# Expert rows added straight into the output, bf16 slot tables and one down-bias product instead of one per expert

## What was changed

- The scatter adds into the output tensor itself. `acc_scratch` and its dump rows are gone: empty slots now carry a row number beyond the bounds, as in the gather. The copy at the end is gone. The four copies of x2 are issued by ScalarE's queue late in the second expert, after the bias has been added into x2.
- The down bias is no longer a pair of matmuls per expert. A token by expert table of gates (`gtab`) is transposed (`gturn`) and multiplied by the whole `b_down` in four pairs of float32 matmuls inside the second expert's gate/up products; VectorE adds each pair into x2.
- `slot_is`, `row_at` and `gate_at` are bf16. Row numbers are two bf16 parts (row within a tile of 128, and the tile's offset), gates three, summed by VectorE after the matmul.
- The logits of tiles 0 and 1 stand between the transposes of `hf`. Two weight tiles instead of three are split before the first rows arrive (`EARLY`); the clearing of `xh`, `xl`, `ah` moves behind the first gather; `x_lo(1)` moves ahead of the last step of the first activation.

```diff
-                          3: [..., ("hfturn", 1), ("hfturn", 2), ("scale", 3), ("hfturn", 3)]}[c]
+                          3: [..., ("hfturn", 1), ("logits", 0), ("hfturn", 2), ("logits", 1), ("scale", 3), ("hfturn", 3)]}[c]
...
-        slot_is = sb("slot_is", [P, NT * TOPK, BLK], F32, 146)
-        gate_at = sb("gate_at", [P, NT * TOPK, E], F32, 152)
-        row_at = sb("row_at", [P, NT * TOPK, E], F32, 138)
+        slot_is = sb("slot_is", [P, NT * TOPK, BLK], BF16, 146)
+        gate_at = sb("gate_at", [P, NT * TOPK, 3, E], BF16, 149)
+        row_at = sb("row_at", [P, NT * TOPK, 2, E], BF16, 138)
...
-        EARLY = NT - 1
+        EARLY = 2
+        BIAS_TILE = (0, 2, 4, 5)
...
-            sp_.dma_start(out[0], acc_d[0:SEQ, :]).then_inc(out_done, 16)
-            sp_.wait_ge(out_done, 16)
...
-            for t in range(NT):
-                act.dma_start(acc_d[t * P:(t + 1) * P, :], x2[:, t, :]).then_inc(acc_in, 16)
-            act.dma_start(acc_d[SEQ:SEQ + BLK, :], x2[0:BLK, 0, :]).then_inc(acc_in, 16)
...
                     if n == PER - 2:
+                        if second:
+                            act.wait_ge(bias_added, NT)
+                            for t in range(NT):
+                                act.dma_start(out[0][t * P:(t + 1) * P, :], x2[:, t, :]).then_inc(acc_in, 16)
                         sig(e)
...
+            def bias_of_pair(r):
+                ...
+                n = r % 2
+                for q in range(2):
+                    t = 2 * (r // 2) + q
+                    mm = pe.matmul(ps[:, 4 + q, :], gturn[t * E:(t + 1) * E, :], bd4[t * E:(t + 1) * E, 512 * n:512 * n + 512],
+                                   start=True, stop=True)
+                mm.then_inc(bias_done, 1)
...
-            def down_bias(rows_=P):
-                for n in range(2):
-                    pe.matmul(ps[0:rows_, 4 + n, :], onesb[32 * n:32 * n + 3, 0:rows_], b_dn[32 * n:32 * n + 3, :], start=True, stop=False)
...
+                    if isinstance(e, int) and e == 1 and k in BIAS_TILE:
+                        bias_of_pair(BIAS_TILE.index(k))
...
-                down_bias()
...
+            def add_bias(r):
+                dve.wait_ge(bias_done, r + 1)
+                n = r % 2
+                two = x2[:, 2 * (r // 2):2 * (r // 2) + 2, 512 * n:512 * n + 512]
+                dve.tensor_tensor(two, two, ps[:, 4:6, :], ALU.add).then_inc(bias_added, 1)
...
-                pool.indirect_dma_start(acc_d[:, :], bass.IndirectOffsetOnAxis(ap=now[:, 1:2], axis=0), yo[:, :], None,
-                                        bounds_check=column + (SEQ + BLK - 1), oob_is_err=True, compute_op=ALU.add).then_inc(into, 16)
+                pool.indirect_dma_start(out[0], bass.IndirectOffsetOnAxis(ap=now[:, 1:2], axis=0), yo[:, :], None,
+                                        bounds_check=column + (SEQ + BLK - 1), oob_is_err=False, compute_op=ALU.add).then_inc(into, 16)
...
             gather(0, xg_in)
-            pool.wait_ge(acc_in, 16 * (NT + 1))
+            for part in (xh, xl, ah):
+                pool.memset(part[:, :, BLK:P].bitcast(F32), 0.0).then_inc(pads, 1)
```

More of the change, by code:

```diff
@@ L289, in build @@
         i8 = sb("i8", [P, NT, 8], U32, 193)
-        rows = sb("rows", [P, NT * TOPK + 1], U32, 193.375)
+        rows = sb("rows", [P, NT * TOPK], U32, 193.375)
         keep = sb("keep", [P, 256], F32, 201)
@@ L293, in build @@
         pk, idx, rowf = (keep[:, COLS + 16 * q:COLS + 16 * q + 16] for q in range(3))
[L294 to L298 removed]
+        tilef, rowp = rt[:, 1300:1300 + NT * TOPK], rt[:, 1320:1320 + NT * TOPK]
+        found, left = rcols(1340, E)[0:BLK], rt[:, 1380:1380 + NT * TOPK]
+        gwh = sb("gwh", [P, 3, NT * TOPK], BF16, 192.5)
+        slot_is = sb("slot_is", [P, NT * TOPK, BLK], BF16, 146)
+        slot_all = sb("slot_all", [P, NT * TOPK, BLK], F32, 146)
+        gate_at = sb("gate_at", [P, NT * TOPK, 3, E], BF16, 149)
+        row_at = sb("row_at", [P, NT * TOPK, 2, E], BF16, 138)
+        emptyf = rcols(1000, E)[0:BLK]
         all_at = sb("all_at", [P, NT * TOPK, COLS], F32, 48)
         more_jj, more_tif = (sb(f"more_{q}", [P, NT * TOPK], F32, 60 + 0.25 * q_) for q_, q in enumerate(("jj", "tif")))
[L301 removed]
+        emptyf_all = sb("emptyf_all", [BLK, COLS], F32, 61)
         mskb = sb("mskb", [P, NT, E], BF16, 193.5)
@@ L397, in build @@
         e_used = sem("e_used")
-        parts_out, pads, bgu_in, bdn_in = sem("parts_out"), sem("pads"), sem("bgu_in"), sem("bdn_in")
+        al_pad = sem("al_pad")
+        parts_out, pads, bgu_in = sem("parts_out"), sem("pads"), sem("bgu_in")
+        bd_in, gtab_ready, gtab_turned, gturn_ready, bias_done, bias_added = (
+            sem(x) for x in ("bd_in", "gtab_ready", "gtab_turned", "gturn_ready", "bias_done", "bias_added"))
         pool_part = sem("pool_part")
@@ L500, in body @@
                         load(0, n)
-                    sp_.wait_ge(parts_out, 32)
+                    sp_.wait_ge(parts_out, 16)
                     load_gu_bias(0, bgu_in)
+                    sp_.wait_ge(hf_out, 16 * NT)
+                    sp_.wait_ge(hf_turned, NT)
+                    for t in range(NT):
+                        sp_.dma_start(bd4[t * E:(t + 1) * E, :], a["b_down"][0]).then_inc(bd_in, 16)
                     for n in range(SLOTS, GU):
@@ L605, in body @@
                         hi_split(1, n)
+                        if n == 0:
+                            act.wait_ge(gates_summed, 1)
+                            act.activation(gsum[:, 0:1], gneg[:, 0:1], ACT.Sigmoid)
                     sig(0)
@@ L640, in routing_act, with routing_pe @@
                     i_.then_inc(more_y, 1)
[L642 to L650, removed]
+        def routing_pe(pe, logits):
             def positions(h):
@@ L662, in slots @@
                 for x_ in range(h * 2 * TOPK, (h + 1) * 2 * TOPK):
-                    mm = pe.matmul(ps[0:BLK, LOGIT, 2 * E:3 * E], slot_is[:, x_, :], row_at[:, x_, :],
+                    mm = pe.matmul(ps[0:BLK, LOGIT, 2 * E:4 * E], slot_is[:, x_, :], row_at[:, x_, :, :],
                                    start=(x_ == 0), stop=(x_ == NT * TOPK - 1))
                 mm.then_inc(slots_done, 1)
-            for t in range(NT - 1):
-                logits(t)
+            logits(2)
             positions(0)
@@ L680, in gate_slots @@
                 for x_ in range(NT * TOPK):
-                    mm = pe.matmul(ps[0:BLK, 4, 0:E], slot_is[:, x_, :], gate_at[:, x_, :], start=(x_ == 0), stop=(x_ == NT * TOPK - 1))
+                    mm = pe.matmul(ps[0:BLK, 4, 0:3 * E], slot_is[:, x_, :], gate_at[:, x_, :, :], start=(x_ == 0), stop=(x_ == NT * TOPK - 1))
                 mm.then_inc(gslot_summed, 1)
+                pe.wait_ge(gtab_ready, 1)
+                pe.transpose(ps[:, 5, 0:P], gtab.rearrange("p t e -> p (t e)"), ident[:, :]).then_inc(gtab_turned, 1)
+            def bias_of_pair(r):
+                if r == 0:
+                    pe.wait_ge(gturn_ready, 1)
+                    pe.wait_ge(bd_in, 16 * NT)
+                else:
+                    pe.wait_ge(bias_added, r)
+                n = r % 2
[4 more added lines that the diff above has]
+                mm.then_inc(bias_done, 1)
             def turn_x(e):
@@ L740, in run_dn @@
                                 mm = pe.matmul(ps[:, 4 + n, :], x_[:, 2 * m + kk, :],
-                                               w_[:, m % BUFS, FF * kk + 512 * n:FF * kk + 512 * n + 512], start=False,
+                                               w_[:, m % BUFS, FF * kk + 512 * n:FF * kk + 512 * n + 512],
+                                               start=(m == 0 and kk == 0 and z_ == 0),
                                                stop=(m == DN - 1 and kk == 1 and z_ == 2))
@@ L822, in routing_dve @@
                     dve.tensor_reduce(mskb[:, two, :], hot.rearrange("p (t k) e -> p t e k", k=TOPK), AX.X, ALU.add).then_inc(msk_ready, 1)
-                dve.tensor_tensor(row_at[:, eight, :], hot, rowf[:, eight].unsqueeze(2).broadcast_to([P, 2 * TOPK, E]), ALU.mult)
+                for q, part in enumerate((rowp, tilef)):
+                    dve.tensor_tensor(row_at[:, eight, q, :], hot, part[:, eight].unsqueeze(2).broadcast_to([P, 2 * TOPK, E]), ALU.mult)
                 dve.wait_ge(pos_done, h + 1)
@@ L849, in weigh_slots @@
                 link(i_)
-                i_ = dve.tensor_tensor(gate_at[:, :, :], oneh, gw.rearrange("p t k -> p (t k)").unsqueeze(2).broadcast_to([P, NT * TOPK, E]), ALU.mult)
+                flat = gw.rearrange("p t k -> p (t k)")
+                link(dve.tensor_copy(gwh[:, 0, :], flat))
+                link(dve.tensor_tensor(left, flat, gwh[:, 0, :], ALU.subtract))
+                link(dve.tensor_copy(gwh[:, 1, :], left))
+                link(dve.tensor_tensor(left, left, gwh[:, 1, :], ALU.subtract))
+                link(dve.tensor_copy(gwh[:, 2, :], left))
+                for q in range(3):
```

(55 more changed lines are left out.)

53 lines of the change are left out of this document (20 added, 33 removed).

## The computation

```python
def moe_ffn(h, w_router, b_router, w_gate_up, b_gate_up, w_down, b_down):
    logits = (h @ w_router + b_router).astype(jnp.float32)
    top_val, top_idx = lax.top_k(logits, TOP_K)          # 4 of 32
    gate = jax.nn.softmax(top_val, axis=-1)
    ...
    def expert_block(args):
        xb, e = args
        gu = xb @ w_gate_up[e] + b_gate_up[e]            # 1024 -> 2048
        g, lin = jnp.split(gu, 2, axis=-1)
        g = jnp.minimum(g, SWIGLU_LIMIT)
        lin = jnp.clip(lin, -SWIGLU_LIMIT, SWIGLU_LIMIT)
        act = g * jax.nn.sigmoid(SWIGLU_ALPHA * g) * (lin + 1.0)
        return act @ w_down[e] + b_down[e]               # 1024 -> 1024
    ...
    return jnp.einsum('tk,tkd->td', gate.astype(y_assign.dtype), y_assign)

def reference(...):
    ...
    x = x + merged @ w_o[l]                              # x2 in the kernel
    hf = rms_norm(x, ffn_norm_g[l]).reshape(b * s, d)
    y = moe_ffn(hf, ...)
    x = x + y.reshape(b, s, d).astype(x.dtype)
    return x
```

## The kernel as it stood

| | |
|---|---|
| time, median of 3 runs | 1758.2 us (1755.18 to 1758.66) |
| time of the profiled execution | 1753.43 us |
| its span in the profile | 1751.2 us |
| TensorE (PE) busy | 1685.0 us (96%) |
| VectorE (DVE) busy | 1320.8 us (75%) |
| ScalarE (ACT) busy | 1075.1 us (61%) |
| GpSimd (POOL) busy | 204.2 us (12%) |
| DMA | 480.35 MB, mean 274 GB/s |
| chain that ended last | PE 93%, DVE 2%, ACT 2%, issue 1% |

### Profiler output for the unedited kernel

The page is one execution under the profiler, slowest core; times in us unless marked ns, Lnnn a source line. Parts: engine busy times, 40 slices in busy tenths (PEclk is TensorE's granted clock), DMA queues, the critical chain, the costliest instruction groups (busy, mean ns, idle before and its releaser), DMA issues.

```text
span 1751.2 us, 22623 instructions
## 1 busy us (share of the span) xinstructions
PE 1685.0 (96%) x7846; PEld 1359.2 (78%) x7846; DVE 1320.8 (75%) x1022; ACT 1075.1 (61%) x965; POOL 204.2 (12%) x190
## 2 busy tenths in 40 slices
PE   6999999999999699999999999999999999999995
PEld 5768777668887678888888888888888888888884
DVE  5773544344444679899989998999899989998993
ACT  6553235462234366777777777777777777777772
POOL 3300000000000101211121112111211121112110
PEclk9999999999999699999999999999999999999998
DMA  7323121103233689999999999999999999999993
GB/s 262 110 72 106 63 72 49 48 25 120 97 130 136 230 305 345 370 369 389 380 373 370 380 388 374 364 389 386 376 364 382 390 378 368 384 386 373 368 387 110
DMA packets 104872, 480.35 MB, mean 274 GB/s; under 512 B 10320, under 2 KB 10912, under 8 KB 72032
## 3 DMA queue, kind: packets, MB, share of 16 engines
q1 hardware_dynamic: 94864, 450.46, 67.5%
q0 software_dynamic: 8704, 24.75, 6.2%
q10 hardware_dynamic: 1264, 4.59, 0.7%
HBM read 466.58 MB, written 19.86 MB: 278 GB/s over the span
## 4 chain that ended last, share of the span: by engine, by line
PE 93%; DVE 2%; ACT 2%; issue 1%; DMA 0%; POOL 0%; POOLq 0%; ACTq 0%; DVEq 0%
PE ps L719 40%; PE ps L1231 22%; PE ps L740 20%; PE ps L1298 1%; PE ps L689 1%; PE ps L1311 1%; PE ps L696 1%; PE ps L1322 1%; PE ps L707 1%; PE ps L648 1%; PE ps L702 1%; PE ps L1242 1%; PE ps L1282 0%; DMA xg<-hf_scratch,now 0%; PE ps L1263 0%
## 5 line engine op out<-in xcount | busy, mean ns | idle before, releaser
L802 DVE TENSOR_TENSOR el<-ring,eh 128x2048 fp32r<-128x2048 f32 x384 | 860.2, 2284 | 101.9 <-ACT eh L547 101.9
L547 ACT ACTIVATE eh<-ring 128x2048 fp32r<-128x2048 f32 x384 | 728.7, 1917 | 160.8 <-PE ps L719 110.8
L719 PE MATMUL ps<-eh,xh 128*128 128x512 f32 x1024 | 280.0, 396 | 3.3 <-DVE xl L862 3.3
L719 PE MATMUL ps<-eh,xl 128*128 128x512 f32 x1024 | 275.5, 391 | 0.0
L719 PE MATMUL ps<-el,xh 128*128 128x512 f32 x1024 | 275.4, 391 | 0.0
L719 PEld LDWEIGHTS ps<-eh,xh 128*128 128x128 f32 x1024 | 191.3, 189 | 49.1 <-DVE el L802 5.9
L719 PEld LDWEIGHTS ps<-el,xh 128*128 128x128 f32 x1024 | 193.4, 189 | 40.5
L719 PEld LDWEIGHTS ps<-eh,xl 128*128 128x128 f32 x1024 | 193.4, 189 | 40.3
L1378 DVE TENSOR_TENSOR wl<-ring,wh 128x2048 fp32r<-128x2048 f32 x40 | 92.9, 2324 | 90.6 <-ACT wh L1080 90.6
L740 PE MATMUL ps<-eh,ah 128*128 128x512 f32 x512 | 161.2, 396 | 0.0
L740 PE MATMUL ps<-eh,al 128*128 128x512 f32 x512 | 158.2, 390 | 0.0
(11 more groups left out here) (261 smaller groups left out, 1816.5 us busy)
## 6 DMA issues: line engine op xcount, KB each, us to landing
ring<-in_w_gate_up_dram SPq DMA_DIRECT2D x256, 1024.0 KB, 9.2
ring<-in_w_down_dram SPq DMA_DIRECT2D x128, 1024.0 KB, 8.7
ring<-in_w_in_dram SPq DMA_DIRECT2D x26, 1024.0 KB, 5.1
ring<-in_w_mem_kv_dram SPq DMA_DIRECT2D x4, 1024.0 KB, 7.2
ring<-in_w_o_dram SPq DMA_DIRECT2D x4, 1024.0 KB, 5.0
xm<-in_x_dram SPq DMA_DIRECT2D x4, 512.0 KB, 10.8
ring<-in_w_br_sb_dram SPq DMA_DIRECT2D x2, 1024.0 KB, 5.1
ring<-in_w_br_conv_dram SPq DMA_DIRECT2D x2, 1024.0 KB, 5.3
```

The lines of the kernel that those rows point to most:

```text
L547: act.activation(eh[:, n % BUFS, :], ring[:, slot_of(e, n), :], ACT.Copy).then_inc(w_hi, 1)
L719: mm = pe.matmul(ps[:, n, :], x_[:, k, :], w_[:, k % BUFS, 512 * n:512 * n + 512], start=False, stop=(k == GU - 1 and z_ == 2))
L802: dve.tensor_tensor(el[:, n % BUFS, :], ring[:, slot_of(e, n), :], eh[:, n % BUFS, :].bitcast(F32), ALU.subtract).then_inc(w_lo, 1)
```

## Expected

TensorE was taken to bound the kernel wherever the change acts on the experts. The terms -10.2 - 10.3 - 4 - 1.2 + 5.2 gave -20.5 us, or 1737.7 us; predicted 1737.5 us, range 1731 to 1746 us.

## Measured

Faster: a run takes 1.6% less time than it did.

| | before | after |
|---|---|---|
| time, median | 1758.1 us (4 runs, 1755.18 to 1758.66) | 1728.86 us (4 runs, 1728.31 to 1731.4) |
| ratio | | 0.9841, 95% interval 0.9825 to 0.9857 |
| span of the profiled execution | 1751.2 us | 1727.2 us |
| TensorE busy | 1685.0 us | 1664.8 us |
| VectorE busy | 1320.8 us | 1329.0 us |

The two profiled spans differ by 24.0 us only, as the profiled execution of before took 1753.43 us, less than each of the four timed ones.

A forecast was written before the change was run, and what follows sets the result against it.

The forecast's parts named there:

- the down bias: Experts: two bias matmuls stand on TensorE's chain with 0.32 us per expert; removing them saves 10.2 us over 32 experts.
- the copy at the end: End of kernel: the copy is wholly exposed, nothing follows it; removing it saves 10.3 us.
- The routing: Routing up to the first gathered rows: TensorE idles 9.63 us until they arrive; everything ahead counts, 4 us less in all.
- the second expert: Second expert's gate/up products: added bias matmuls, with an allowance for additions and copies of x2, cost 5.2 us.
- Moving two logits between transposes: Routing: logits moved into the gaps between the transposes save 2 us.
- The bf16 tables: Routing: second half of slot matmuls falls from 2.77 to under 1 us, counted 2 us; VectorE's table work returns 0.5 us.
- The gather: Routing: the gather no longer shares the DMA with the x2 copies, perhaps 0.5 us less.
- Splitting the second expert's rows earlier: First to second expert: first products waited 1.79 us for `xl`; moving `x_lo(1)` ahead brings it 1.2 us forward.
- The eight new bias products: Second expert: eight f32 bias matmuls with 512 columns, 0.59 us each alone, add 4.7 us to the chain.
- the additions to x2: Second expert: VectorE's four additions and the x2 copies should fit into slack, with 0.5 us as allowance.
- a weight stream that cannot follow shorter experts: Experts: the 10.2 us turn into waits, half clock returns some 15 us, ending about 1763 us; chance of slower 0.02.

## Afterwards

### Why the forecast was right in direction and too small

The forecast was 1737.5 us, with 1731 to 1746 us as its range, and the kernel took 1728.86 us against 1758.1 us before. The main cause of the gain is the down bias taken out of the experts: the kernel before without it (its output then lacks this bias) took 1739.92 us instead of 1755.5 us, 15.6 us less. The products that replace it in the second expert give back 4.2 us, so the exchange is worth some 11 us of the 29.2 us, its largest part.

Between the two traces 20.5 us were forecast and 24.0 us came, which lies inside the forecast's range of 12 to 27 us. That it fits so well is in part luck, as the two largest errors nearly cancel: the down bias was put 5.6 us too low and the copy at the end 7.0 us too high. The routing gained 2.0 us more than forecast, the second expert lost 1.0 us less, and the mixers, whose work the change leaves as it is, came 2.0 us earlier by chance. What took the time below the range is the further 5 us between the traces and the timed runs.

**The down bias was mis-sized.** The forecast took the 0.32 us that the two bias matmuls show on the chain of waits, 10.2 us over 32 experts. They cost 0.47 to 0.50 us, for an expert fell from 35.07 to 34.60 us without them, and to 34.57 us in the changed kernel: 32 times this is 15.0 to 16.0 us, and the traces show 15.8 us. The missing part stood in the next row of the same chain of waits (the work that ended last, followed back). The down products behind the 3-row matmuls took 11.11 us, and 10.92 us behind the transposes, as the first weight load waited until the small matmuls were nearly through (idle 0.23 us). The same two matmuls over all 128 rows left 10.90 us for the products, so the gap comes with the matmuls over few rows and not with the step from bf16 to float32. Over 3 rows the two also ran side by side, over 128 rows one behind the other; whether the number of rows or this makes the gap stays open. The Trainium skill, page "TensorE: Matmul & The Clock Gate", section "Step-by-step: what each phase is for", says that a weight load is pulled ahead of running matmuls where the row groups do not conflict or the load goes to the background weight buffer. The traces agree behind the transposes, where the load starts ahead of their end (1340.34 us against 1340.59 us), and behind the 3-row pair no such overlap is seen.

**The copy at the end was not wholly exposed.** The forecast gave it all 10.3 us from its issue to the end of the span. With the copy gone and only the targets of the scatter and of the copies of x2 changed, the time from the last scatter's issue to the end fell from 17.0 to 13.9 us; in the changed kernel it is 13.7 us. In the changed kernel there is a closing stretch of some 8 us between the landing of the last scatter, 5.5 us from its issue, and the end of the span. Before, the copy landed 10.0 us from its issue and the span ended 0.4 us later, so most of this stretch must have run beside the copy; that is worked out and not seen step by step. With the branch for crowded experts left out on all engines, 15.0 us instead of 16.1 us lie behind the last product, so the branch is only 1.1 us of the stretch. What the rest is stays open. The Trainium skill, page "Runtime: NRT & Kernel Launch", section "The ~15µs preamble/postamble breakdown", lists about 1.5 us of barrier, 1.5 us of semaphore reset and 2 us of a further barrier with the reset of the DMA rings behind a kernel, which makes an estimate of 5 us; no run here shows these steps one by one.

**The routing gained more than the 4 us forecast.** From the first transposes of `hf` to the first gathered rows it took 37.8 us and takes 31.8 us.
- Moving two logits between transposes was to bring 2 us. In this pair of profiles it brought 0.1 us: VectorE began its second half 20.05 us into the stretch before and 19.91 us after, as TensorE's granted clock had fallen earlier (0.50 from 565 to 570 us, against 0.89 before). In two other profiles of the old order the clock fell about as early, and the stretch was 24.1 and 24.2 us; in three others of the new order it was 19.1 to 19.5 us long. So the move is worth 0.1 to 5 us, by the moment at which the clock falls.
- The bf16 tables were to bring 1.5 us net and brought 2.1 us: from the second half's start to the list of rows 8.65 us became 6.58 us, of which the slot matmuls, 2.77 us before and 0.85 us after, are 1.9 us.
- The gather was to gain 0.5 us, by the copies of x2 leaving. It gained 3.8 us, from 9.07 to 5.31 us, by another part of the same change: VectorE's first weight splits now wait until GpSimd has issued the gather. With that wait removed it was 9.07 us again; with the copies put back it stayed at 5.36 us. So the reason was wrong as well as the size. While VectorE splits, GpSimd's issue takes 2.29 to 2.39 us instead of 1.07 to 1.08 us, and the slots that the splits free let 1 MB weight loads start 0.9 us before this issue ends, and not 2.7 us behind it. The first is 1.2 us of the 3.8 us; that the second is the rest fits, but no run shows it alone. The Trainium skill, page "SBUF — State Buffer", section "Who interferes with whom", says that a VectorE `tensor_tensor` with both inputs in SBUF contends with GpSimd's reads, and infers that it does not hold up the writing of descriptors. Here the issue of the gather beside just such an operation took twice as long, which fits the first half. The gather takes its row numbers from `now` in SBUF, so whether the writing of its descriptors was held up as well no run here tells.

**What held.** Splitting the second expert's rows earlier (`xl`) was to bring 1.2 us in the first expert and brought 1.1 us. The eight new bias products were to add 4.7 us and the additions to x2 0.5 us more; the second expert's gate/up stretch grew by 4.2 us. What spoke most for a slower kernel, a weight stream that cannot follow shorter experts, did not happen: the stream kept up, as TensorE has no wait between experts in the steady stretch.

**Between the traces and the times, 5 us.** The traces differ by 24.0 us and the medians by 29.2 us. The profiles give one reason. Up to the first gathered rows, with the routing of before, it took 37.8 us in two profiles (before, and the bias left out) and 41.8 and 41.5 us in two others (the scatter straight into the output, the bias over 128 rows). In the latter two the clock had gone to 0.50 by 565 us, so the logits of three tiles took 10.3 us instead of 7.0 us. With the changed routing it was 31.8, 31.4 and 31.4 us in three profiles, and 34.7 us with VectorE's wait for the gather left out. So the routing gained 6 to 10 us, depending on when the clock falls, and the profiled execution of before had, by chance, the shorter of its two routings. For the timed runs without a profile this is likely and not shown. Chance also moved the mixers: the first transposes of `hf` came between 553.8 and 557.4 us in all eight profiles.

### What to carry to other kernels

Price a small matmul in a TensorE-bound loop from the end of the group ahead of it to the end of the group behind it, with and without it, since its own row misses the weight load that it leaves exposed; here 0.32 us on the row were 0.50 us in the loop. Price a last transfer by what would still follow without it, and not by its distance from the end of the span. Where a GpSimd gather is the wait that TensorE sits in, look at what VectorE and the load queue do during its issue, and let the gather go first.

### What the runs showed of the hardware

- A float32 weight load behind two bf16 matmuls over 3 rows was not hidden, 0.23 us idle in each of the 32 experts, and the two together took 0.32 us of the chain; the same pair over 128 rows took 0.44 us and hid the load.
- The issue of the first gather on GpSimd took 1.07 to 1.08 us alone and 2.29 to 2.39 us beside a VectorE subtraction of two SBUF operands.
- Where nothing follows the last scatter, the span ends 12.0 to 12.4 us behind the end of its issue row (1.45 us long), and 11.1 us without the branch for crowded experts; the scatter lands 5.2 to 5.5 us from its issue.
- In the routing TensorE's granted clock goes from 2.4 to 1.2 GHz at a moment that differs between executions, and the same 24 logit matmuls take 7.0 or 10.3 us.
